# A hybrid attention and convolution layer on eight cores: keys in another order, later assumed arrivals, and other space for the output buffers

**Profiler page.** The page is one execution under the profiler, slowest core; times in us unless marked ns, Lnnn a source line. Parts: engine busy times, 40 slices in busy tenths (PEclk is TensorE's granted clock), DMA queues, the critical chain, the costliest instruction groups (busy, mean ns, idle before and its releaser), DMA issues.

```text
span 1493.4 us, 30865 instructions; the slowest of 8 cores (1483.4 to 1493.4 us)
## 1 busy us (share of the span) xinstructions
PE 1459.0 (98%) x13388; PEld 845.8 (57%) x13388; DVE 876.6 (59%) x1109; ACT 677.6 (45%) x1065; POOL 184.6 (12%) x356
## 2 busy tenths in 40 slices
PE   9989999999999999999999999999998999999997
PEld 8655866667765444444445676557764444444443
DVE  4855366581385597454366447665486797444455
ACT  5763565664565323432223556665574321222222
POOL 2630000000000102210112000001000111000011
PEclk9999999999999999999999999999999999999999
DMA  9876323322233345663399423323331333212167
GB/s 286 244 175 165 95 46 91 63 40 53 63 53 105 65 64 112 172 165 71 64 282 280 101 48 52 92 46 82 54 75 39 58 50 64 40 27 40 22 209 241
DMA packets 70945, 152.77 MB, mean 102 GB/s; under 512 B 13437, under 2 KB 23065, under 8 KB 70554
## 3 DMA queue, kind: packets, MB, share of 16 engines
q1 hardware_dynamic: 46474, 106.49, 22.7%
q0 software_dynamic: 24336, 44.31, 20.2%
HBM read 166.68 MB, written 28.39 MB: 131 GB/s over the span
## 4 chain that ended last, share of the span: by engine, by line
PE 86%; DMA 9%; DVE 2%; POOL 1%; issue 1%; ACT 0%; SPq 0%; DVEq 0%; POOLq 0%; ACTq 0%
PE ps L444 78%; PE ps L456 8%; DMA Y<-xw 3%; DMA y<-Y 1%; DMA Y<-vp 1%; DVE Y L399 1%; DMA Y<-fgvec 1%; DVE Y L408 1%; DMA Y<-xt 1%; DMA Y<-rs 1%; DMA rs<-Y 1%; POOL stat L418 0%; POOL stat L592 0%; ACT Y L395 0%; SPq L475 0%
## 5 line engine op out<-in xcount | busy, mean ns | idle before, releaser
L444 PE MATMUL ps<-hnT,wbf 128*128 128x512 bf16 (+2 forms) x4448 | 903.3, 359 | 10.6 <-DVE Y L399 8.6
L444 PEld LDWEIGHTS ps<-hnT,wbf 128*128 128x128 bf16 x4448 | 400.1, 98 | 453.9 <-DVE Y L399 11.6
L395 ACT ACTIVATE Y<-ps 128x1024 bf16<-128x1024 f32 (+2 forms) x296 | 243.6, 862 | 219.3 <-PE ps L444 142.9
L431 ACT ACTIVATE Y<-ps 128x512 bf16<-128x512 f32 (+3 forms) x401 | 212.6, 536 | 261.0 <-PE ps L444 245.5
L399 DVE TENSOR_TENSOR Y<-ps,Y 128x512 f32<-128x512 f32 (+1 forms) x200 | 153.6, 801 | 256.7 <-PE ps L456 237.4
L408 DVE SCALAR_TENSOR_TENSOR Y<-Y,ps 128x512 f32<-128x512 f32 x192 | 130.9, 684 | 198.6 <-PE ps L444 165.4
L444 PE MATMUL ps<-wbf,hnT 128*128 128x128 bf16 (+1 forms) x2976 | 221.1, 234 | 4.7 <-DVE Y L432 4.7
L444 PEld LDWEIGHTS ps<-wbf,hnT 128*128 128x128 bf16 x2976 | 213.2, 116 | 15.5 <-DVE Y L432 5.0
L475 POOL DMA_DIRECT2D wbf<-wblk x151 | 83.3, 553 | 890.6 <-PE ps L444 878.4
L395 ACT ACTIVATE Y<-ps,cf 128x512 f32<-128x512 f32 x128 | 87.8, 687 | 217.2 <-PE ps L444 211.4
L399 DVE TENSOR_TENSOR Y<-Y,et 128x1024 bf16<-128x1024 bf16 x192 | 129.1, 688 | 12.7 <-ACT Y L395 9.3
(11 more groups left out here) (37 smaller groups left out, 385.6 us busy)
## 6 DMA issues: line engine op xcount, KB each, us to landing
Y<-xw SPq DMA_DIRECT2D x80, 512.0 KB, 8.0
wbf<-wblk POOLq DMA_DIRECT2D x151, 256.0 KB, 5.1
y<-Y SPq DMA_DIRECT2D x31, 512.0 KB, 4.2
Y<-xt SPq DMA_DIRECT2D x28, 512.0 KB, 9.9
Y<-wblk POOLq DMA_DIRECT2D x18, 256.0 KB, 4.9
vp<-Y SPq DMA_DIRECT2D x48, 96.0 KB, 1.6
Y<-wblk SPq DMA_DIRECT2D x7, 512.0 KB, 13.3
et<-etab SPq DMA_DIRECT2D x8, 384.0 KB, 5.4
```

The lines of the kernel that those rows point to most:

```text
L395: R.add("act", [lambda e: e.activation(out=out.a, in_=in_.a, func=func, scale=scale, **kw)], c_act(in_.n) + (0.2 if accum is not None else ...
L431: return e.activation(out=out.a, in_=in_.a, func=AF.Copy)
L444: fns = [(lambda e, m=m: e.matmul(m[0].a, lhsT=m[1].a, rhs=m[2].a, start=m[3], stop=m[4])) for m in mms]
```

**Timings so far.**

| | before |
|---|---|
| three timed runs | 1495.79, 1701.77, 1768.76 us |
| profiled execution, its own time | 1494.95 us |
| profiled span, slowest of 8 cores (fastest core) | 1493.4 us (1483.4) |
| mean granted TensorE clock, by core | 0.994 to 0.997 |
| TensorE (PE) busy | 1459.0 us, 98% |
| VectorE (DVE) busy | 876.6 us, 59% |
| ScalarE (ACT) busy | 677.6 us, 45% |
| GpSimd (POOL) busy | 184.6 us, 12% |
| chain that ended last, share of PE | 86% |
| chain that ended last, share of DMA | 9% |

**Task.**

```python
hn = _rmsnorm(x, norm_g)
proj = jnp.einsum('bsd,de->bse', hn, w_in)          # 1024 -> 9216
q, k, v, z_a, hc, gb, gc, z_b, g = jnp.split(proj, _split_points(), axis=-1)
for gi in range(N_GROUPS):                          # dilations 1, 4, 16; 8 heads of 64 each
    dil = DILATIONS[gi]
    radius = WINDOWS[gi] // (2 * dil)               # 64 keys on either side, by stride
    o, l = _dilated_band_attention(q[:, :, gi], k[:, :, gi], v[:, :, gi], dil, radius, slopes[gi])
    outs.append(o)
    lses.append(l)
wts = jax.nn.softmax(jnp.stack(lses), axis=0)
attn = jnp.einsum('gbsh,gbshd->bshd', wts, jnp.stack(outs))
a = jnp.einsum('bsc,cd->bsd', jax.nn.silu(z_a) * attn, w_attn_out)
u = gc * hc
conv = conv_w[0] * up[:, :-2] + conv_w[1] * up[:, 1:-1] + conv_w[2] * up[:, 2:]
c = jnp.einsum('bsc,cd->bsd', jax.nn.silu(z_b) * (gb * conv), w_conv_out)
merged = g_a * a + g_c * c                          # g_a, g_c: sigmoid gates
y = _rmsnorm(x + jnp.einsum('bsd,de->bse', merged, w_o), final_g)
```

**Patch.** There are five edits. Of the third unit's keys, only those of the core's own tokens stand ahead of its queries; the four outer ones stand behind. The factor rows at the start get assumed lags of 4 and 4 us in place of 1 and 2, the token loads there 4 in place of 3, and the third unit's weights are loaded in two parts, the value weights behind a later event. In the second half, the four gate projections of the last pair of heads (`fin_gate`) move from the last unit into the one before. The final norm's vector is loaded in merge step 6 in place of after the merge, and lies at 88 KB in place of 16; the five output buffers lie at 104, 100, 92, 96 and 0 KB in place of 104, 0, 4, 8 and 12. One `spread` of the second half's tokens moves into merge step 6, and four `scaled` move two output tiles later.

```diff
-        fgV = yb(16, 4096, F32)
+        fgV = yb(88, 4096, F32)
...
-        xt3 = [yb(104, 4096, F32)] + [yb(4 * i, 4096, F32) for i in range(4)]
+        xt3 = [yb(k, 4096, F32) for k in (104, 100, 92, 96, 0)]
...
-        def stats(t, bufs, junk):
+        def stats(t, bufs, junk, lag=3.0):
...
-            return rms_stat(fetch(t, bufs[i % len(bufs)], 2.2, 3.0), junk.cols(0, 1024), t // 128 % 16)
+            return rms_stat(fetch(t, bufs[i % len(bufs)], 2.2, lag), junk.cols(0, 1024), t // 128 % 16)
-        def spread(t, n, rb):
+        def spread(t, n, rb, lags=(1.0, 2.0)):
...
-            dma("sp", bass.AP(rs_d, t, [[128, m], [1, 128]]), r.a, [r], [d], 0.1, 1.0)
+            dma("sp", bass.AP(rs_d, t, [[128, m], [1, 128]]), r.a, [r], [d], 0.1, lags[0])
...
-            dma("sp", o2.a, bass.AP(rs_d, t, [[0, 128], [1, n]]), [d], [o2], 0.5, 2.0)
+            dma("sp", o2.a, bass.AP(rs_d, t, [[0, 128], [1, n]]), [d], [o2], 0.5, lags[1])
...
-                    by_chunk[2 if h == 0 and (x, c) in ((0, 0), (1, 3)) else 0].append(keys(b0 + 2048 * x + 512 * c, 2048 * x + 512 * c))
+                    by_chunk[2 if h == 0 and 512 * c + 2048 * x not in range(1024, 3072) else 0].append(keys(b0 + 2048 * x + 512 * c, 2048 * x + 512 * c))
...
+                gates = {}
+                if h == 1 and u == 10:
+                    th = thL
+                    for cc, at in enumerate((0, 3, 3, 3)):
+                        gates.setdefault(at, []).append(lambda cc=cc, th=th, s=wslot(unit_group(h, u + 1), 3):
+                                                        fin_gate(h, s, cc, th[cc].cols(0, 512)))
...
-                    if u == 11 and c == 3:
+                    if h == 0 and u == 11 and c == 3:
...
+                    for f in gates.get(c, ()):
+                        f()
...
-                    if dt_ in (2, 4):
+                    if dt_ in (2, 4, 6):
...
+                if dt_ == 6:
+                    load_vec(fgvec, fgV)
...
-                    wload(3, after=hold)
+                    wload(3, (0, 1), [hold[0]])
+                    wload(3, (2, 3), [hold[1]])
...
-                if c < 2:
-                    hold[:] = [rs]
+                if tiles:
+                    hold[c > 1:] = [rs]
...
-                    spread(*far, factor[far])
+                    spread(*far, factor[far], (4.0, 4.0))
...
-            load_vec(fgvec, fgV)
...
+                    out_tile(h, p, (2, 6)[p % 2])
                     if p == 0:
-                        for j in range(2):
-                            spread(WIN + 512 * (2 + j), 512, rb1[2 + j])
-                    if p < 4:
-                        scaled(WIN + 1024, 512, 2 * p, 2, xc2, rb1[2])
-                    out_tile(h, p, (2, 6)[p % 2])
+                        spread(WIN + 1536, 512, rb1[3])
+                    if 1 < p < 6:
+                        scaled(WIN + 1024, 512, 2 * p - 4, 2, xc2, rb1[2])
```

More of the change, by code:

```diff
@@ L641, in spread, with scaled @@
             d = dram_ref("rs", i)
-            dma("sp", bass.AP(rs_d, t, [[128, m], [1, 128]]), r.a, [r], [d], 0.1, 1.0)
+            dma("sp", bass.AP(rs_d, t, [[128, m], [1, 128]]), r.a, [r], [d], 0.1, lags[0])
             o2 = rb.cols(0, n)
-            dma("sp", o2.a, bass.AP(rs_d, t, [[0, 128], [1, n]]), [d], [o2], 0.5, 2.0)
-        def scaled(t, n, k0, nk, bufs, rb):
+            dma("sp", o2.a, bass.AP(rs_d, t, [[0, 128], [1, n]]), [d], [o2], 0.5, lags[1])
+        def scaled(t, n, k0, nk, bufs, rb, lag=4.0):
             i = lnc["i"]
@@ L650, in scaled @@
             o = b.ap(0, [[n, nk], [1, n]])
-            dma("sp", o.a, bass.AP(xt_d, k0 * 128 * XROWS + t, [[XROWS, 128], [128 * XROWS, nk], [1, n]]), [], [o], 2.2, 4.0)
+            dma("sp", o.a, bass.AP(xt_d, k0 * 128 * XROWS + t, [[XROWS, 128], [128 * XROWS, nk], [1, n]]), [], [o], 2.2, lag)
             for j in range(nk):
@@ L1251, in f @@
                 for t in tiles:
-                    rs = stats(t, xs0, jk0)
-                if c < 2:
-                    hold[:] = [rs]
+                    rs = stats(t, xs0, jk0, 4.0)
+                if tiles:
+                    hold[c > 1:] = [rs]
                 if far:
                     factor[far] = rb0[c % 2]
-                    spread(*far, factor[far])
+                    spread(*far, factor[far], (4.0, 4.0))
                 for t, n in near:
@@ L1260, in f @@
                     for k0 in range(0, 8, nk):
-                        scaled(t, n, k0, nk, xc0, factor[t, n])
+                        scaled(t, n, k0, nk, xc0, factor[t, n], 4.0)
             return f
```

**After the run.** New time over old: 0.991, so faster.

The kernel after takes 1481.78 us (median of 6 runs, lowest 1480.76) where the kernel before takes 1497.05 (median of 6 runs, lowest 1492.84). The ratio is 0.991, with a 95% interval of 0.9899 to 0.9922; it leaves out executions in which the cores of a die ran disturbed, in both kernels, while the two medians are over all six runs. At 1497 us the ratio is 13.5 us less.

The account below looks back on a forecast made before the run. TensorE was taken to bound every stage, leaving only its idle gaps to win. Gains of 5 us at the start, 2 between the halves and 1.5 in the last units took 8.5 off 1495: 1486.5, written 1487 us; range 1479 to 1497.

Parts of the forecast that it names:

- TensorE's idle gaps are all that can be won: Whole kernel: TensorE is busy 1459.0 of 1493.4 us and no matmuls go, so only its gaps, about 34 us, can be won.
- A blocked list at the start, and not the amount of work: Start of attention: VectorE has TensorE's awaited work ready, but a `scaled` product waiting for the factors stands ahead in its list.
- The size of that term, 5 of 7.7 us: Start of attention: TensorE waits 1.86, 4.67 and 1.15 us for VectorE, together 7.7 us; 5 us of this is taken back.
- The last units, 1.5 of 4.2 us: Second half's last units: four moved gate projections partly fill TensorE's 4.2 us wait but add VectorE work; 1.5 us gained.
- Between the halves, 2 of 2.5 us: Between the halves: loading the final vector and first input tiles before the merge ends recovers 2 of TensorE's 2.5 us wait.
- Outer keys behind the queries make the later order possible: Start of attention: moving two outer keys behind four queries allows the later order without starving TensorE; no separate size given.
- The later value weights clear the queues a little: Start of attention: loading the value weights later clears the queues a little; no separate size given.
- The fear of late stores: Second half's start: first attention steps wait for late stores from moved output buffers while VectorE's factor work piles up; about 1515 us.

**Why the prediction was right, and which terms were too small.**

**The main cause.** The kernel became 0.9% faster (1497.05 to 1481.78 us, ratio 0.991, 0.9899 to 0.9922) mainly because VectorE's fixed list at the start of attention no longer puts products that wait for a late DMA ahead of copies that TensorE waits for. The three edits there (the assumed lags, the keys' order and the value weights' later load), without the others, took 7.6 us off 1494 (ratio 0.9949, interval 0.9931 to 0.9967); the assumed lags of the factor row and the token loads, alone, took 5.4 us (ratio 0.9964, 0.9951 to 0.9976), although the row of normalisation factors, written to DRAM and read back for those products, was there at 111.2 us where it had been at 112.0. On the slowest cores VectorE's wait for it fell from 10.20 to 3.91 us and TensorE's longest from 4.67 to 2.16. The opposite case, the value weights' later load alone, had the row 3.0 us earlier (median of the cores) and the order unchanged, and took 1.8 us off or nothing (0.9988, 0.9976 to 1.0001). The rest came from gate projections put between attention steps in which TensorE waited (alone 4.6 us, ratio 0.9969, 0.9959 to 0.9979) and, within an amount not resolved, from the earlier vector and the output buffers; with the gates they took 6.0 us (ratio 0.996).

The Trainium skill, page "PSUM — Partial Sum Buffer", section "Engine vs sequencer instructions", calls VectorE's queue strictly first in, first out. The traces agree: for 10.20 us nothing ran on VectorE behind the waiting product, while TensorE waited for a copy that stood there.

**TensorE's idle gaps are all that can be won: right in the main.** The slowest core's TensorE is busy 1459.0 us before and 1458.3 after. On core 4, whose span fell by 15.4 us, the waits fell by 12.2 us, but its busy time fell too, by 3.0 us, with no matmul less.

**A blocked list at the start, and not the amount of work: right.** The forecast named as the cause a product of transposed input with the factor row (`scaled`) that stands in VectorE's list ahead of ready work. The lags alone confirm it.

**The size of that term, 5 of 7.7 us: too small, and the largest error of the sum.** The part at the start came to 7.6 us (4.9 to 10.3). I reasoned that assumed lags of 4 and 4 us are still far short of the 22 us measured for write and read, so a part of the wait must stay. It does, but a smaller one. The list does not have to place the product when its row arrives; it is enough that the next copies stand ahead of it. With all edits PE's waits between 80 and 150 us went from 6.5 to 0.6 us on the middle core, and on core 4 from 7.7 to nothing. With the lags alone 2.8 us stayed on the middle core, with the three edits at the start 1.1.

**A term was missing: the clock.** The forecast counted a wait at its own length, and nothing for the slower matmuls behind it. On core 4 the 64 value matmuls behind the wait of 4.67 us took 5.39 us, and the same 64 took 3.74 just before, because the granted clock was 0.60 and 0.54 in the 4 us behind the wait: 1.65 us more. On core 7 they took 6.48 us behind a wait of 4.30 us. The clock fell in this stretch on seven cores before; with all edits it is 1.00 there on six, and falls on cores 0 and 3, behind the waits of 2.40 and 2.44 us that they keep.

The page "TensorE: Matmul & The Clock Gate" of the Trainium skill, section "HAM oscillation — how this bites in real kernels", describes an array that is throttled again by a wait for data, so that the next group of matmuls starts slowly. The rows here agree that a wait is followed by slow matmuls. They differ in one point, as the clock need not fall during the wait: on core 4 the granted clock was still 1.00 from 114.0 to 114.4 us, when the matmuls had begun again, and 0.51 in the next 0.4 us.

**The last units, 1.5 of 4.2 us: too small.** Four gate projections moved between the attention steps were to fill part of TensorE's waits there, and I took off a good part for the VectorE work that they bring. On core 4 the waits fell from 4.5 to 0.8 us; on the middle core they fell from 3.2 to 0.4 us, and to 0.0 with the gates alone, which took 4.6 us (3.1 to 6.1) off the time. TensorE waited for VectorE there, but each of the three longer waits lasted only 1.2 to 1.8 us in a step of some 5 to 6 us, and one more projection of 1.7 us in the step covers it; VectorE's extra product of 0.7 us did not bring the wait back.

**Between the halves, 2 of 2.5 us: about right, and not separable.** The forecast put this wait down to the final vector, which landed 12.78 us after its issue, and to the first input tiles. Of core 4's two waits the shorter, 0.94 us, stands behind the vector; the longer, 1.52 us, comes 44 us after the vector had landed, and the chain reaches it through stores of output tiles and loads into the buffers that they free. The earlier vector and the other buffer space were not run apart. No core waited more than 0.3 us there after the change. Before it the waits were 0.0 to 4.8 us by core, and in kernels whose edits did not touch this stage the middle core had 0.7 to 2.8 us.

**Outer keys behind the queries make the later order possible: not shown.** With the value weights loaded as before, lags and keys' order together took 4.6 us off (ratio 0.9969), the lags alone 5.4 (0.9964). Here my reading of the change gave an edit a part that no run bears out.

**The later value weights clear the queues a little: right.** Alone they brought the row 3.0 us earlier and at most a small gain, 1.8 us or nothing. On top of the other two edits at the start they took the waits to 170 us from 3.8 to 1.1 us, and the ratio from 0.9969 to 0.9949, with intervals that overlap.

**The fear of late stores: did not come.** The output buffers now lie where the second half's first probabilities and sums go, and the forecast feared about 1515 us if these waited for a store and a load of 10 and 12 us (1495 and 22 are 1517). After the change no core's TensorE waits for another engine between 735 and 920 us; on core 7 a stretch of 74.59 us of projections and output matmuls runs unbroken through the output stage.

In sum the forecast was 1487 us (8.5 off 1495) with a range of 1479 to 1497. The measured 1481.78 lies in it, but the gain was 13.5 us and not 8.5: at the start 7.6 us where 5 were counted, in the last units 4.6 where 1.5 were counted, and between the halves the rest of the 6.0 us, 1.4, where 2 were counted (this last split is within the noise). The places and the cause were right, the two larger terms were too small, and it is the width of the range that took this up.

**What to carry to other kernels.**

Where a program orders each engine's list beforehand with assumed times, look in the trace for an engine that stands on a DMA while another waits for an instruction behind it; here raising the assumed latency of that DMA reordered the list and took 5.4 us off, though the assumption stayed short of the truth. What counted was which of the two instructions stands first in the list: the row 3 us earlier, in the old order, brought 1.8 us or nothing. A TensorE wait should be priced with the slower clock that may follow it: here waits of 2.17 and 2.61 us cost nothing more than themselves, others of 2.17 and 4.67 us cost 1.6 us more, and one of 4.30 us cost at least 2.7 more.

**What the runs showed of the hardware that was not expected.**

The clock does not fall with every wait, and the length of the wait does not settle it. On core 7 of the kernel after, a wait of 2.17 us at 935 us, in which VectorE stood on a load, was followed by a fall to 0.50, and one of 1.17 us at 948.5 us was not. But on core 7 of the kernel before, a wait of the same 2.17 us, which ended at 99.86 us, was not either: the 64 matmuls that came soon behind it took the 3.74 us of full clock. Nor was a longer one on core 0 of that kernel; the granted clock there is 1.00 in every window of 2 us from 130 to 140 us, and the eight matmuls behind it took their usual 1.90 us:

```profile
134.89 1.90 PE L444 MATMUL ps<-hnT,wbf 128*128 128x512 bf16 x8 [2.61 <-DVE Y L399]
```

Timeline of PE on core 7 of the kernel after:

```profile
933.15 1.90 PE L444 MATMUL ps<-hnT,wbf 128*128 128x512 bf16 x8
937.22 3.22 PE L444 MATMUL ps<-hnT,wbf 128*128 128x512 bf16 x8 [2.17 <-DVE Y L399]
940.38 1.60 PE L456 MATMUL ps<-Y 64*128 64x128 bf16 x48
941.91 5.35 PE L444 MATMUL ps<-hnT,wbf 128*128 128x512 bf16 x24
947.20 1.30 PE L456 MATMUL ps<-Y 64*128 64x128 bf16 x48
949.66 3.63 PE L444 MATMUL ps<-hnT,wbf 128*128 128x512 bf16 x16 [1.17 <-DVE Y L399]
```

Windows of the same stretch (columns as above):

```profile
936.00:938.00 2.00, 0.78 (x3) 0.36 (x4) 2.00 (x3) 0.00 (x0) 0.30 (x1) 0.91 0.49 93
938.00:940.00 2.00, 2.00 (x6) 0.59 (x4) 1.32 (x3) 0.00 (x0) 0.00 (x0) 0.50 0.53 94
940.00:942.00 2.00, 2.00 (x51) 1.57 (x50) 0.00 (x0) 0.60 (x1) 0.00 (x0) 0.74 0.00 0
```

Eight matmuls took 3.22 us in place of 1.90 and the 48 behind them 1.60 in place of 1.30, so a wait of 2.17 us cost 1.6 us more than itself. It is the same pattern as at the start: VectorE's list has a copy behind a load (`Y<-vp`, a wait of 4.92 us that ends at 935.75 us) ahead of the sums that TensorE needs:

```profile
935.75 0.43 DVE L432 COPY Y<-patt 128x1024 bf16<-128x1024 bf16 x1 [4.92 <-DMA Y<-vp]
936.10 2.04 DVE L399 TENSOR_TENSOR Y<-ps,Y 128x512 f32<-128x512 f32 x2
```

This change left it as it was. It is the longest wait that core 7 has left. On cores 0 and 3 the longest is the one that remains at the start of attention, 2.40 and 2.44 us, so what the change cured is not gone on every core.
